# Expert second weights in two buffers by turns, for all 32 experts of a mixture-of-experts stage

### What does this kernel compute?

```python
def block_fn(args):
    tok_b, gate_b, e = args
    hid = t[tok_b] @ w1[e] + b1[e]                  # w1[e]: 1024 x 2048
    out = clamped_swiglu(hid) @ w2[e] + b2[e]       # w2[e]: 1024 x 1024
    return out * gate_b[:, None]
```

### What does the change do?

`w2s_1` becomes the buffer of the second weights of every odd expert, and `w2s` that of every even one, each with four semaphores for its slabs. Every expert counts in `w2_used`, so a slab of expert `i` now waits for the use by expert `i - 2`, which had the same buffer; before, it waited for expert `i - 1`. The requests for the second weights of expert `i + 1` now stand where those of expert `i` stood: between slab 0 of `w1s` of `i + 1` and slabs 1 to 3 of `w1s` of `i + 1`. The second weights of expert 1 come in four requests in place of two. The requests up to `w1s` slab 0 of expert 3 are in the same order as before, and so are the last seven.

```diff
@@ load_slab @@
-                    if not (isinstance(i, int) and i == 0):
+                    if not (isinstance(i, int) and i < 2):
                         sp.wait_ge(w2_used, (i - 2) * 4 + (k + 1))
-                    sp.dma_start(w2d[:, k, :], w2v[bass.ds(e, 1), :, k, :].rearrange("a p c -> (a p) c")).then_inc(w2_in[k], 16)
+                    sp.dma_start((w2d_1 if odd else w2d)[:, k, :],
+                                 w2v[bass.ds(e, 1), :, k, :].rearrange("a p c -> (a p) c")).then_inc((w2_in_odd if odd else w2_in)[k], 16)
+
+            def load_first(i, first, last):
+                for n in range(first, last):
+                    load_slab(i, n)
+
+            def load_second(i, odd):
+                for n in range(W1_SLABS, W1_SLABS + 4):
+                    load_slab(i, n, odd)
@@ the order of the requests @@
-            for k in range(2):
-                sp.dma_start(w2d_1[:, 2 * k:2 * k + 2, :], w2v[1, :, 2 * k:2 * k + 2, :]).then_inc(w2_1_in, 16)
+            load_second(1, True)
...
-            def load_expert(i, last=False):
-
-                for n in range(AHEAD // 2, W1_SLABS):
-                    load_slab(i, n)
-                if not last:
-                    for n in range(AHEAD // 2):
-                        load_slab(i + 1, n)
-                for n in range(W1_SLABS, W1_SLABS + 4):
-                    load_slab(i, n)
...
-            with sp.Fori(3, E - 1) as i:
-                load_expert(i)
-            load_expert(E - 1, last=True)
+            kept = AHEAD // 2
+            load_first(1, 0, W1_SLABS)
+            load_first(2, 0, kept)
+            load_second(2, False)
+            with sp.Fori(1, E // 2 - 1) as pair:
+                for odd in range(2):
+                    load_first(pair * 2 + odd, kept, W1_SLABS)
+                    load_first(pair * 2 + odd + 1, 0, kept)
+                    load_second(pair * 2 + odd + 1, not odd)
+            load_first(E - 2, kept, W1_SLABS)
+            load_first(E - 1, 0, W1_SLABS)
+            load_second(E - 1, True)
@@ TensorE, the matmuls with second weights @@
-                    w2 = w2s
-                    if isinstance(i, int) and i == 1:
-                        w2 = w2s_1
-                        pe.wait_ge(w2_1_in, 2 * 16)
-                    elif f % 2 == 0:
-                        pe.wait_ge(w2_in[f // 2], 16 if first else i * 16)
+                    w2 = (w2s, w2s_1)[at % 2]
+                    if f % 2 == 0:
+                        pe.wait_ge((w2_in, w2_in_odd)[at % 2][f // 2], i // 2 * 16 + 16)
...
-                            if w2 is w2s:
-                                pe.sem_inc(w2_used, 1)
-                        elif w2 is w2s:
+                            pe.sem_inc(w2_used, 1)
+                        else:
                             last.then_inc(w2_used, 1)
```

More of the change, by code:

```diff
@@ L434, in bass_hybrid_gla_rwkv7_moe_block @@
         w2_in = [sem(f"w2_in{k}") for k in range(4)]
-        w2_1_in, bias_in, rw_ready = sem("w2_1_in"), sem("bias_in"), sem("rw_ready")
+        bias_in, rw_ready = sem("bias_in"), sem("rw_ready")
+        w2_in_odd = [sem(f"w2_in_odd{k}") for k in range(4)]
         w1_used, w2_used = sem("w1_used"), sem("w2_used")
@@ L542, in _, with load_slab @@
             w2d_1 = w2s_1[:, :, :].rearrange("p (n two) c -> p n (two c)", two=2)
-            def load_slab(i, n):
+            def load_slab(i, n, odd=False):
                 e = i % E
@@ L631, in _ @@
             with sp.If(most > SLOTS):
[L632 to L636, removed]
+                load_first(E, 0, kept)
+                with sp.Fori(E // 2, PASSES * E // 2 - 1) as pair:
+                    for odd in range(2):
+                        load_first(pair * 2 + odd, kept, W1_SLABS)
+                        load_first(pair * 2 + odd + 1, 0, kept)
+                        load_second(pair * 2 + odd, bool(odd))
+                load_first(PASSES * E - 2, kept, W1_SLABS)
+                load_first(PASSES * E - 1, 0, kept)
+                load_second(PASSES * E - 2, False)
+                load_first(PASSES * E - 1, kept, W1_SLABS)
+                load_second(PASSES * E - 1, True)
             for tt in range(NT):
```

### Where does the old version spend its time?

How to read it: one execution, slowest core, us unless ns; L and a number is a source line. 1 busy time by engine, 2 the same in 40 slices (tenths; PEclk the granted TensorE clock), 3 DMA queues, 4 the chain that set the end, 5 groups by cost and what they waited for, 6 DMA issues and landing times.

```text
span 1437.5 us, 24015 instructions
## 1 busy us (share of the span) xinstructions
PE 1302.2 (91%) x9849; PEld 716.4 (50%) x9849; DVE 530.1 (37%) x1060; ACT 350.7 (24%) x639; POOL 193.5 (13%) x169
## 2 busy tenths in 40 slices
PE   7978989999999999999889998879988999888986
PEld 6978878887799733333323332323333333323332
DVE  6756675754266523232212222123221322113223
ACT  4554746554254411010001100001000100001001
POOL 3673564612110100000000000000000000000000
PEclk9999999999999999999999999989999999999999
DMA  6532323211279899999999999999999999999994
GB/s 192 163 90 90 89 61 89 89 61 61 89 242 369 304 406 395 419 425 426 427 425 424 426 425 427 423 423 427 427 424 426 424 426 426 425 424 426 426 425 169
DMA packets 92281, 457.70 MB, mean 318 GB/s; under 512 B 7451, under 2 KB 57731, under 8 KB 59411
## 3 DMA queue, kind: packets, MB, share of 16 engines
q1 hardware_dynamic: 91984, 456.13, 78.8%
q10 hardware_dynamic: 195, 0.05, 0.0%
HBM read 455.12 MB, written 1.05 MB: 317 GB/s over the span
## 4 chain that ended last, share of the span: by engine, by line
PE 46%; DMA 42%; DVE 6%; issue 2%; POOL 2%; ACT 1%; SPq 0%; PEldq 0%; DVEq 0%; ACTq 0%
DMA w1s<-in_expert_w_dram 40%; PE pair L2287 15%; PE pair L1781 5%; PE bank L1781 5%; PE bank L2330 4%; POOL w_lo L712 2%; DVE mT L1394 1%; PE bank L2250 1%; DMA wring<-in_w_out_dram 1%; DVE u L1216 1%; PE bank L2283 1%; DVE u L1210 1%; PE bank L1929 1%; PE pair L1929 1%; PE pair L2370 0%
## 5 line engine op out<-in xcount | busy, mean ns | idle before, releaser
L2287 PE MATMUL pair<-w1s,xg 128*64 128x512 f32 x2048 | 480.6, 603 | 75.8 <-DMA w1s<-in_expert_w_dram 66.0
L2287 PEld LDWEIGHTS pair<-w1s,xg 128*64 128x64 f32 x2048 | 140.3, 137 | 354.3 <-issue 254.8
L2330 PE MATMUL bank<-w2s,actT 128*64 128x512 f32 x1024 | 226.7, 595 | 0.0
L1623 DVE TENSOR_SCALAR ehot<-headones,same 128x128 fp32r<-128x128 f32 x33 | 9.5, 287 | 392.7 <-PE pair L2287 392.6
L712 POOL TENSOR_TENSOR w_lo<-wring,w_hi 128x512 fp32r<-128x512 f32 (+1 forms) x96 | 130.5, 1393 | 89.2 <-ACT w_hi L775 89.1
L2330 PEld LDWEIGHTS bank<-w2s,actT 128*64 128x64 f32 x1024 | 70.8, 137 | 139.7 <-issue 139.7
L1076 ACT ACTIVATE work<-work 128x512 f32<-128x512 f32 x32 | 20.3, 633 | 452.9 <-DVE work L1644 452.9
L1669 DVE TENSOR_TENSOR xs<-xs,pair 128x512 f32<-128x512 f32 x126 | 80.7, 682 | 117.3 <-PE pair L2373 114.0
L1634 DVE SCALAR_TENSOR_TENSOR eo_lo<-bank,slot_gate,eo_hi 128x512 fp32r<-128x512 f32 x32 | 24.0, 751 | 188.6 <-ACT eo_hi L1085 188.6
L1085 ACT ACTIVATE eo_hi<-bank,slot_gate 128x512 fp32r<-128x512 f32 x32 | 22.0, 688 | 284.5 <-PE bank L2330 284.5
L1781 PE MATMUL pair<-hT_hi,w_hi 128*128 128x256 f32 x184 | 55.1, 300 | 4.1 <-DVE hT_lo L1176 4.1
(11 more groups left out here) (514 smaller groups left out, 2028.2 us busy)
## 6 DMA issues: line engine op xcount, KB each, us to landing
w1s<-in_expert_w_dram SPq DMA_DIRECT2D x128, 2048.0 KB, 25.0
w2s<-in_expert_w_dram SPq DMA_DIRECT2D x124, 1024.0 KB, 23.2
wring<-in_w_in_dram SPq DMA_DIRECT2D x29, 1024.0 KB, 5.3
wring<-in_w_in_dram SPq DMA_DIRECT2D x8, 512.0 KB, 4.6
wring<-in_w_branch_a_dram SPq DMA_DIRECT2D x4, 1024.0 KB, 7.5
wring<-in_w_branch_b_dram SPq DMA_DIRECT2D x4, 1024.0 KB, 6.4
wring<-in_w_out_dram SPq DMA_DIRECT2D x4, 1024.0 KB, 7.7
w2s<-in_expert_w_dram SPq DMA_DIRECT2D x2, 2048.0 KB, 9.8
```

The lines of the kernel that those rows point to most:

```text
L2287: last = pe.matmul(banks[1 + j // 2][64 * (j % 2):64 * (j % 2) + 64, :], x[:, k, :], w1s[:, k, 512 * j:512 * j + 512], start=False, stop=( ...
L2330: last = pe.matmul(banks[5][64 * dh:64 * dh + 64, :], actT[:, 2 * q + b, 64 * half:64 * half + 64], w2[:, f, 512 * dh:512 * dh + 512], sta ...
```

### How fast was the old version?

| what | value |
|---|---|
| time, median of 3 runs | 1441.15 us (1438.54 to 1442.65) |
| time of the profiled execution | 1439.95 us |
| its span in the trace | 1437.5 us |
| TensorE busy (matmuls) | 1302.2 us, 91% |
| VectorE, ScalarE, GpSimd busy | 37%, 24%, 13% |
| bytes read from HBM | 455.12 MB |
| chain that ended last, by engine | PE 46%, DMA 42%, DVE 6% |
| chain, largest lines | DMA into `w1s` 40%, TensorE L2287 15% |
| `w1s` requests | 128 of 2048 KB, 25.0 us to landing (median) |
| `w2s` requests | 124 of 1024 KB, 23.2 us to landing (median) |
| `w2s_1` requests | 2 of 2048 KB, 9.8 us to landing |

### What did the forecast say?

The prediction took the expert stage as bound by the weight stream, not TensorE. Filled dips of 1.7, 1.1 and 0.6 us gave 3.4 us, so 1441.15 - 3.4, about 1437.8 us, range 1434.2 to 1441.3 us.

### Faster or slower?

About level: a run takes 0.23% more time than it did.

The changed kernel takes 1444.19 us (median of 20 runs, 1441.6 to 1447.05), the kernel before 1440.6 us (20 runs, 1437.23 to 1442.93). The ratio is 1.0023 with a 95% interval of 1.0017 to 1.0029: slower by some 3.3 us. The profiled execution took 1442.07 us, its span is 1439.6 us, 2.1 us above that of the kernel before.

A forecast was written before the change was run, and what follows sets the result against it.

The forecast's parts named there:

- The weight stream bounds the stage: Expert stage: DMA at 425 GB/s, not TensorE, sets the pace; 12.6 MB or 29.6 us an expert, whichever buffer is used.
- the dips of the DMA engines behind 545 us: Early expert stage: three 5 us windows at 279, 328 and 374 GB/s, together 3.4 us short of 425, which the change fills.
- The same bytes go ahead of the last first-weight slab as before: Kernel end: last first-weight slab, landed at 1408.8 us, has unchanged bytes ahead and work behind; nothing won beyond 3.4 us.
- The strongest way to the other side: Queue dry before last expert's slabs 1 to 3, or first-weight space freed late: some 5 us lost, about 1446 us; slower 0.06.

### Why was the prediction wrong?

The forecast was 1437.8 us, 3.4 us faster; measured was a slowdown of 3.3 us.

The main cause: TensorE's last two experts became the end of the kernel. With second weights asked for one expert early, 4.2 MB more stand ahead of each expert's first-weight slabs 1 to 3. The last such slab of expert 30 landed at 1384.2 us in place of 1379.2. Behind it come 26.5 us of TensorE's work for one expert and 28.7 us to the end of the kernel, 55.4 us with small gaps, whatever the stream does: 1439.6 us, against 1437.5 before. That this order at the end is what costs was shown by making that change alone: with only expert 30's second weights moved forward the kernel took 1446.79 us, ratio 1.0047 (1.0033 to 1.0061). Moving them back in the changed kernel brought it to 1440.71 us, ratio 1.0001.

Point by point:

- The weight stream bounds the stage, at 29.6 us an expert: right in the middle of the stage. 426 GB/s and full DMA engines stood in the window from 1300 to 1400 us of the changed kernel too. At the end of the changed kernel it no longer holds.
- The change fills the dips of the DMA engines behind 545 us, worth 3.4 us: right. From 545 to 580 us the rate rose from 385 to 425 GB/s, 3.3 us of transfer, and the last first-weight slab landed at 1405.2 in place of 1408.75 us. With second weights asked for early only up to expert 26, and in their old places for 27 to 31, the gain reached the end: 1437.77 us, 3.0 us faster than the kernel before, ratio 0.9978 (0.9967 to 0.9988), and the time that was forecast for the whole change. With the old places from expert 15 on it was 1437.72 us.
- The same bytes go ahead of the last first-weight slab as before, and the same work follows it, so the end moves with that landing: the bytes do, and this is the step that failed. I took the last landing for the cause of the end and followed one chain only. In the kernel before, TensorE had come to expert 31's slabs 1 to 3 and waited up to 1.25 us for each. In the changed kernel it was still at expert 30 when slabs 1 and 2 landed, and reached slab 3 some 5.6 us after its landing. The other chain (the last slab of expert 30, then compute alone) stood at 1379.2 + 55.4 = 1434.6 us in the trace before, only 2.9 us short of the end. Made alone, the move of expert 30's second weights delayed that slab by 9.1 us (1388.3 us); in the changed kernel it was 5.0 us late, so some 4 us were given back, 3.3 of them in the dips. This could have been worked out ahead: 4.2 MB at 425 GB/s are 9.9 us, and 1434.6 + 9.9 - 3.4 is 1441.1 us, 3.6 us above the span before.
- The strongest way to the other side, about 1446 us, was a queue that runs dry at the end, or first weights that second ones push back and that then free their space late, so that the stream loses time. The queue did not run dry: the DMA engines moved 426 GB/s from 1384 to 1400 us. Space did come free late, as the last slab was asked for at 1388.6 in place of 1383.6 us, but the stream lost nothing by it: with less in the queue ahead of it the slab took 16.6 us in place of 25.1. The loss came with the stream full, in TensorE's work behind expert 30's slab, which this way did not name.

The same rule holds for earlier experts, which I missed once more after the result. TensorE takes 26.5 us for an expert and the stream 29.5, so each expert works off only 3 us of a delay of 9 to 10 us. With expert 30's second weights back in their old place, expert 29's slab set the end (1356.3 + 82.0 = 1438.3 us), and no gain came; with those of the four experts 27 to 30 back it came. In that kernel's trace TensorE worked through experts 27 to 29 without a wait for a slab and then waited for the stream again.

The second buffer itself costs nothing that a run shows: with two buffers and the old order of requests the kernel took 1441.47 us, ratio 1.0004 (0.9995 to 1.0013).

What stays open: the spans of the two profiled executions differ by 2.1 us, the medians by 3.6, and some 0.8 of the 4 us given back are not accounted for. Part of the gap between spans and medians may be the granted clock, since executions of the changed kernel with a mean clock of 0.991 or more averaged 1442.9 us and those with 0.989 or less 1445.8 us. But the kernel before also gained time with a better clock, 1.1 us in one set of runs and 2.7 us in another, so this isn't shown.

### What carries over to other kernels?

Where a stream of transfers bounds a loop, the end is the latest of several sums, one for each stage: the landing of what that stage needs, plus all the compute from there to the end. Prefetching an operand that is needed late moves every operand behind it in the queue, and each stage pays with its landing; before such a change, add the extra transfer time to the sum of the last few stages, not only to the last landing. Prefetch deep where the engine has data in stock, and go back to the order of use for the last stages: here the delay of 9.9 us over the 3 us that TensorE gains on the stream in each stage makes three to four of them. Four were enough and one was not; two and three were not run.

### What did the runs show of the hardware?

- In each of the eight traces, of the kernels before and after and of the six variants, TensorE stood still once for 6.5 to 7.3 us with no wait that the profile names, after the second weights of expert 15, where its loop over eight experts goes back to its beginning. The chain of the kernel after has it as follows (L2291 is the matmul with first weights)

```profile
958.75 6.36 issue
965.11 10.23 PE pair L2291 x40
```

  and the 40 matmuls behind it took 10.23 us in place of 8.80; the granted clock was 0.57 from 960 to 968 us, after 1.00 in the window before. By the Trainium skill (Runtime: NRT & Kernel Launch, "Instruction fetch mechanics") a taken branch to code outside the fetched window has to wait for that code. The place of the gap agrees; no run here varied it, so its cause is not shown. In the kernel after it shows no cost at the end: the DMA engines kept 428 GB/s through it, and TensorE, faster than the stream, caught up by about 1003 us. With the old order of requests from expert 15 on, the change of order came just there, and between 900 and 1000 us the stream moved 411 GB/s in place of 425, some 3.3 us of transfer less. That may be part of why this kernel's profiled execution (1441.69 us) was so much longer than its median of 1437.72 us; no other of its executions has a trace, so this isn't shown.
- The stream from HBM held 424 to 426 GB/s in each window of 100 us from 700 to 1400 us of the kernels before and after, with only SyncE asking and requests waiting some 25 us each. The Trainium skill (DMA: Bandwidth & Descriptors, "Where 436 GB/s comes from") puts the limit of HBM at about 358 GB/s a core, a stack's 716 GB/s shared by two cores, and says that it binds such transfers. In this case one core was at work and the trace shows 425, so that limit did not bind here; the measurement decides. By the fabric ceiling of 435 GB/s in the same section of the Trainium skill the stream stood at 98%, an estimate.
